# Hybrid decoder step on 8 cores: two neighbouring 1 MiB weight units brought by one 2 MiB transfer with 16 KiB rows

## The chip, the cores and the metric

The kernel runs on all 8 cores of one Trainium2 chip. Each core has TensorE (PE in the profile), VectorE (DVE), ScalarE (ACT), GpSimd (POOL) and SyncE (SP), which only issues transfers here, and 16 DMA engines. The metric is the device time in microseconds of the slowest core. Every core reads the whole of the weights from its own copies in HBM and works on its own tokens; the cores exchange nothing.

## What is computed

One layer of a decoder with two head groups, for a prompt of 16 meta and 512 other tokens and for 8 sample tokens, in float32. Each core has 64 tokens of the prompt (with a window of 128 before them) and one sample token. Cut to what matters here:

```python
hn = rms_norm(hp, norm1_g)
bg, cg, xc, q, k, v = project(hn, w_in)                  # 2048 x 4608
u = cg * xc
cy = short_conv(pad(u), conv_w)
ao = attn_prompt(rope(q), rope(k), v, sinks)             # window 128
hp = hp + merge_groups(bg, cy, ao, conv_g, attn_g, w_out)   # 2048 x 2048
hp = hp + swiglu(rms_norm(hp, norm2_g), w_gate, w_up, w_down)  # 2048 x 5632, twice, and 5632 x 2048
y = rms_norm(hp, final_norm_g)
```

The weights are 184 MiB for a core. They dwarf everything else that it reads or writes.

## The kernel before

**Units.** The weights are cut on the host into 184 units of 1 MiB: 128 partitions x 2048 floats, which are four tiles of 128 rows (of the contraction) x 512 columns. Units 0 to 35 are `w_in` (0 to 3 keys and values, 4 to 11 queries, 12 to 35 the convolution's), 36 to 51 `w_out`, 52 to 139 gate and up by turns of four, 140 to 183 `w_down`. In HBM a unit has rows of 8 KiB at a pitch of `ROW` = 2176 floats.

**What happens to a unit.** SyncE brings it into `raw[:, n % 10, :]`, one of ten buffers, with one transfer (line 385), and its landing counts up a semaphore of that buffer, `raw_in[n % 10]`. ScalarE copies it to `w_hi` (four buffers) in a form rounded for TensorE (`hi`, line 637). VectorE makes the residue `w_lo` = raw - w_hi of 1664 columns (line 854), GpSimd that of the other 384 (line 1128). TensorE then multiplies for each of the four tiles: w_hi by the high part of the activations, w_lo by the high part, w_hi by the low part (lines 418 to 420), 12 matmuls a unit (24 for units 0 to 3, which serve window and block). Its last matmul counts up `unit_done`.

**Order.** Each engine's program is written out by hand as a loop over n, with other work called at fixed n. ScalarE and VectorE split the activations between the first units (`x_high`, `x_low`, four tiles ahead of each of units 1 to 3). VectorE then sums the squares of x at n = 4 (line 1042) and runs `keys_values` at n = 7, ahead of its residue of unit 8. At n = 43 to 57 come the residual and the second norm. In `w_down`, `residual2(2)` stands on VectorE behind the residue of unit 175 and `square_h2(2)` on ScalarE behind unit 176.

**Transfers.** SyncE waits at line 380, from unit 10 on, until `unit_done` tells that unit n - 10 is done, since it uses that buffer, and issues the transfer. Units 0 and 175 to 183 are `FINE`: they come in four parts with 2 KiB rows, each with a semaphore of its own, and are handled by parts. The first four units have the four parts of `x_t` issued ahead of them; the tables follow unit 4, `x_blk` unit 12.

Of the kernel before, what the change touches and what calls it, by code (L numbers as in the profile page):

```python
# [29 lines left out]
P = 128  # L30
# [4 lines left out]
CONV = 1024  # L35
# [24 lines left out]
KT = D_MODEL // P  # L60
# [3 lines left out]
CHUNK = 512  # L64
UK = 4
UNIT = UK * CHUNK
ROW = UNIT + 128
KV_DIM = N_KV * HEAD
RAW = 10
SPLIT = 4  # L70
# [17 lines left out]
FINE = (0, *range(LAST - 8, U_END))  # L88
POOL_TILE = 1
X_ORDER = 12  # L90


Y_DVE, Y_ACT = slice(0, 1280), slice(1280, D_MODEL)
# [34 lines left out]
    return n + (UK - 2) * fine_before(n) + ((1, 1, 2, 3)[k] if n in FINE else 1)  # L128


class Semaphores:

    def __init__(self, sem):

        self.xt_in = [sem(f"xt_in{i}") for i in range(KT // UK)]
        self.x_blk_in = sem("x_blk_in")
        self.raw_in = [sem(f"raw_in{i}") for i in range(RAW)]
        self.part_in = {n: [sem(f"part_in{n}_{k}") for k in range(UK)] for n in FINE}
        self.par_in = sem("par_in")
        self.tab_in = sem("tab_in")  # L140
        self.ident_in = sem("ident_in")
        self.state_in = sem("state_in")
        self.kc_in = sem("kc_in")
        self.vc_in = sem("vc_in")
        self.gf_in = sem("gf_in")

        self.hi_made = sem("hi_made")
        self.lo_made = sem("lo_made")
        self.lo_pool = sem("lo_pool")
        self.unit_done = sem("unit_done")  # L150

        self.ones_made = sem("ones_made")
        self.pads_zeroed = sem("pads_zeroed")
        self.state_placed = sem("state_placed")

        self.x_hi = sem("x_hi")
        self.x_lo = sem("x_lo")
        self.x_squared = sem("x_squared")
        self.x_summed = sem("x_summed")
        self.ss1_done = sem("ss1_done")  # L160
        self.root1_made = sem("root1_made")
        self.rstd1_made = sem("rstd1_made")

        self.k_roped = sem("k_roped")
        self.v_made = sem("v_made")
        self.k_turned = sem("k_turned")
        self.kt_copied = sem("kt_copied")
        self.q_roped = sem("q_roped")
        self.q_turned = sem("q_turned")
        self.qt_copied = sem("qt_copied")  # L170
        self.scores_done = sem("scores_done")
        self.neg_max_made = sem("neg_max_made")
        self.exp_made = sem("exp_made")
        self.prob_made = sem("prob_made")
        self.prob_turned = sem("prob_turned")
        self.pt_copied = sem("pt_copied")
        self.values_done = sem("values_done")

        self.s_scores_done = sem("s_scores_done")
        self.s_neg_max_made = sem("s_neg_max_made")  # L180
        self.s_exp_made = sem("s_exp_made")
        self.s_prob_made = sem("s_prob_made")
        self.s_prob_turned = sem("s_prob_turned")
        self.s_pt_copied = sem("s_pt_copied")
        self.s_values_done = sem("s_values_done")

        self.c_copied = sem("c_copied")
        self.u_made = sem("u_made")
        self.u_turned = sem("u_turned")
        self.u_placed = sem("u_placed")  # L190
        self.cy_made = sem("cy_made")
        self.b_copied = sem("b_copied")
        self.b_turned = sem("b_turned")
        self.yc_made = sem("yc_made")

        self.ao_copied = sem("ao_copied")
        self.ao_squared = sem("ao_squared")
        self.yc_squared = sem("yc_squared")
        self.ssa_done = sem("ssa_done")
        self.ssc_done = sem("ssc_done")  # L200
        self.roota_made = sem("roota_made")
        self.rootc_made = sem("rootc_made")
        self.mo_hi = sem("mo_hi")
        self.mo_lo = sem("mo_lo")

        self.h1_made = sem("h1_made")
        self.h1_turned = sem("h1_turned")
        self.h1_squared = sem("h1_squared")
        self.hn2_hi = sem("hn2_hi")
        self.hn2_lo = sem("hn2_lo")  # L210
        self.ss2_made = sem("ss2_made")
        self.root2_made = sem("root2_made")
        self.rstd2_made = sem("rstd2_made")

        self.silu_made = sem("silu_made")
        self.f_made = sem("f_made")
        self.f_turned = sem("f_turned")
        self.f_hi = sem("f_hi")
        self.f_lo = sem("f_lo")
        self.h2_made = sem("h2_made")  # L220
        self.h2_squared = sem("h2_squared")
        self.ssf_made = sem("ssf_made")
        self.rootf_made = sem("rootf_made")
        self.rstdf_made = sem("rstdf_made")
        self.yg_made = sem("yg_made")
        self.y_made = sem("y_made")
        self.y_made_act = sem("y_made_act")

        self.dve_step = sem("dve_step")
        self.pool_step = sem("pool_step")  # L230

        self.stored = sem("stored")
        self.y_stored = sem("y_stored")


def build(nc, t):

    ctx = ExitStack()
    with ctx:
# [96 lines left out]
        s = Semaphores(lambda name: ctx.enter_context(nc.semaphore(name)))  # L336
        block = ctx.enter_context(nc.Block())

        def unit_src(n):
            if n < U_OUT:  # L340
                return t["w_in"][n, :, 0:UNIT]
            if n < U_FF:
                return t["w_out"][n - U_OUT, :, 0:UNIT]
            if n < U_DOWN:
                return t["w_ff"][n - U_FF, :, 0:UNIT]
            return t["w_down"][n - U_DOWN, :, 0:UNIT]

        def chunk(c):
            return slice(CHUNK * c, CHUNK * c + CHUNK)
# [21 lines left out]
        @block.sync  # L371
        def _(sp):

            for n in range(U_END):
                if n < KT // UK:

                    four = slice(UK * n, UK * n + UK)
                    sp.dma_start(x_t[:, four, :], t["x_t"][:, four, :]).then_inc(s.xt_in[n], 16)
                if n >= RAW:
                    sp.wait_ge(s.unit_done, n - RAW + 1)  # L380
                if n in FINE:
                    for k in range(UK):
                        sp.dma_start(raw[:, n % RAW, k_part(k)], unit_src(n)[:, k_part(k)]).then_inc(s.part_in[n][k], 16)
                else:
                    sp.dma_start(raw[:, n % RAW, :], unit_src(n)).then_inc(s.raw_in[n % RAW], 16)
                if n == KT // UK:
                    sp.dma_start(tab[:, :], t["tab"]).then_inc(s.tab_in, 16)
                    sp.dma_start(ident[:, :], t["ident"]).then_inc(s.ident_in, 16)
                    sp.dma_start(kc[:, :, 0:WINDOW], t["kc"]).then_inc(s.kc_in, 16)
                    sp.dma_start(vc[:, :], t["vc"]).then_inc(s.vc_in, 16)  # L390
                    sp.dma_start(state[:, :, :], t["state"]).then_inc(s.state_in, 16)
                if n == X_ORDER:
                    sp.dma_start(x_blk[0:OWN, :], t["x_blk"][0:OWN, :]).then_inc(s.x_blk_in, 16)
                    sp.dma_start(x_blk[OWN:BLK, :], t["x_blk"][OWN:BLK, :]).then_inc(s.x_blk_in, 16)

            sp.wait_ge(s.y_made, 1)
            store(sp, Y_DVE)
            sp.wait_ge(s.y_stored, 4 * 16)
# [222 lines left out]
        def _(act):  # L621
            act.dma_start(par[:, :], t["par"]).then_inc(s.par_in, 16)

            def hi(n):

                if n >= SPLIT:
                    act.wait_ge(s.unit_done, n - SPLIT + 1)
                if n in FINE:
                    for k in range(UK):
                        if n == 0:  # L630
                            x_high(k)
                        act.wait_ge(s.part_in[n][k], 16)
                        act.activation(w_hi[:, n % SPLIT, k_part(k)], raw[:, n % RAW, k_part(k)], ACT.Copy  # L633
                                       ).then_inc(s.hi_made, 1)
                    return
                act.wait_ge(s.raw_in[n % RAW], 16 * ((n - sum(f % RAW == n % RAW for f in FINE if f < n)) // RAW + 1))
                act.activation(w_hi[:, n % SPLIT, :], raw[:, n % RAW, :], ACT.Copy).then_inc(s.hi_made, 1)  # L637

            def x_high(k):
# [556 lines left out]
def units(w):  # L1196

    rows, cols = w.shape
    w = w.reshape(rows // (UK * P), UK, P, cols // CHUNK, CHUNK).transpose(3, 0, 2, 1, 4).reshape(-1, P, UNIT)
    return np.concatenate([w, np.zeros((w.shape[0], P, ROW - UNIT), np.float32)], axis=2)  # L1200


def by_feature(g):
# [4 lines left out]
def lay_out(a):  # L1208
# [4 lines left out]
    kv0 = q0 + ATTN  # L1213
    conv = np.arange(3 * CONV).reshape(3, 2, CHUNK)[[1, 2, 0]].transpose(1, 0, 2).reshape(-1)
    cols = np.concatenate([np.arange(kv0, kv0 + 2 * KV_DIM), q0 + pairs, conv])
    w_in = units(a["w_in"][0][:, cols])
    w_out = units(a["w_out"][0][np.concatenate([CONV + pairs, np.arange(CONV)])])
    gate, up = (units(a[n][0]).reshape(FF_ROUNDS, 1, KT // UK, P, ROW) for n in ("w_gate", "w_up"))
    w_ff = np.concatenate([gate, up], axis=1).reshape(-1, P, ROW)
    w_down = units(a["w_down"][0])  # L1220

    sinks = a["attn_sinks"][0]
    sink_rows = np.repeat(sinks.reshape(N_KV * HP, 2).T, OWN, axis=0)
# [77 lines left out]
```

## Time and profile before

| | |
|---|---|
| median of 3 runs | 627.64 us (626.53 to 629.22) |
| profiled execution, its own time | 627.16 us |
| its slowest core's span | core 2, 625.6 us |
| spans of the eight cores | 618.2 to 625.6 us |
| mean granted TensorE clock | 0.977 to 0.990 |
| busy: PE, DVE, ACT, POOL | 89%, 73%, 64%, 76% of the span |
| read from HBM by the core | 196.17 MB |
| transferred, mean | 316 GB/s over the span |

The profile follows one execution. Its own time is the span plus what lies around it. A matmul's record includes time in which the next one already runs, so PE's busy share overstates how near it is to its limit. "Idle before" in a row is the engine's idle time ahead of that instruction, and the name behind `<-` is what ended it. SPq is SyncE, which does nothing but issue and wait.

### The profile page before, as it was taken

To read this page: it belongs to the slowest core of one execution; us is meant where nothing else is said; L and a number is where in the kernel's file an instruction comes from. 1 tells how busy PE (TensorE), PEld (TensorE's weight loads), DVE (VectorE), ACT (ScalarE), POOL (GpSimd) and SP (SyncE) were. 2 spreads that over 40 slices of the span, in tenths; PEclk is the share of its full clock that TensorE was granted. 3 is DMA by queue.
4 is the path that set the end of the run, shared out by engine and by line. 5 is a ranking of instruction groups with operands and counts; after the bars stand their busy time and mean duration, and the time that the engine had idled before them with its cause. 6 is when DMAs were issued, how large, how long until landed. Compare 5 with 4: busy or idle time off the path is not lost.

```text
span 625.6 us, 7864 instructions; the slowest of 8 cores (618.2 to 625.6 us)
## 1 busy us (share of the span) xinstructions
PE 559.6 (89%) x2450; PEld 324.7 (52%) x2450; DVE 454.4 (73%) x361; ACT 401.2 (64%) x358; POOL 476.4 (76%) x219
## 2 busy tenths in 40 slices
PE   3897998899899999998999999899898998989693
PEld 2564565566456565654545555455454544545352
DVE  3999979979689998656666666656666665576961
ACT  4664668776588776666666666666666656667742
POOL 2762673977798399888888888988888887898750
PEclk9898999999899999999999999999999999999988
DMA  8999999999999999999999999999999999999921
GB/s 226 327 332 310 312 329 340 337 337 335 331 320 338 336 314 347 335 339 337 330 340 334 340 335 337 339 321 340 340 342 337 339 323 338 340 336 314 307 102 34
DMA packets 33042, 197.90 MB, mean 316 GB/s; under 512 B 4012, under 2 KB 4678, under 8 KB 10596
## 3 DMA queue, kind: packets, MB, share of 16 engines
q1 hardware_dynamic: 32408, 195.93, 94.2%
q0 software_dynamic: 368, 1.23, 0.6%
q8 instruction: 21, 0.34, 0.2%
q10 hardware_dynamic: 226, 0.24, 0.1%
q14 instruction: 19, 0.16, 0.1%
HBM read 196.17 MB, written 1.21 MB: 316 GB/s over the span
## 4 chain that ended last, share of the span: by engine, by line
PE 37%; DMA 36%; DVE 11%; ACT 6%; issue 6%; POOL 1%; SPq 0%; DVEq 0%; ACTq 0%; POOLq 0%
DMA raw<-w_ff_in 19%; DMA raw<-w_down_in 15%; PE bank L418 12%; PE bank L419 12%; PE bank L420 12%; DVE w_lo L854 6%; ACT w_hi L637 4%; DMA raw<-w_in_in 2%; POOL w_lo L1128 1%; DVE mo_lo L872 1%; DVE w_lo L849 1%; DVE rot L883 1%; PE bank L426 1%; DVE h L1027 0%; ACT mo_hi L652 0%
## 5 line engine op out<-in xcount | busy, mean ns | idle before, releaser
L1128 POOL TENSOR_TENSOR w_lo<-raw,w_hi 128x384 fp32r<-128x384 f32 (+1 forms) x184 | 445.5, 2431 | 126.9 <-ACT w_hi L637 108.6
L854 DVE TENSOR_TENSOR w_lo<-raw,w_hi 128x1664 fp32r<-128x1664 f32 x174 | 353.2, 2043 | 136.4 <-ACT w_hi L637 135.4
L637 ACT ACTIVATE w_hi<-raw 128x2048 fp32r<-128x2048 f32 x174 | 332.4, 1916 | 154.6 <-DMA raw<-w_ff_in 81.2
L418 PE MATMUL bank<-w_hi,hn_hi 128*67 128x512 f32 x352 | 139.3, 396 | 6.4 <-DVE w_lo L854 5.8
L419 PE MATMUL bank<-w_lo,hn_hi 128*67 128x512 f32 x352 | 138.5, 394 | 0.0
L420 PE MATMUL bank<-w_hi,hn_lo 128*67 128x512 f32 x352 | 138.3, 393 | 0.0
L418 PE MATMUL bank<-w_hi,x_hi 128*67 128x512 f32 (+1 forms) x160 | 66.3, 414 | 22.3 <-DVE w_lo L854 12.1
L418 PE MATMUL bank<-w_hi,f_hi 128*67 128x512 f32 x176 | 71.1, 404 | 14.3 <-DVE w_lo L854 8.3
L418 PEld LDWEIGHTS bank<-w_hi,hn_hi 128*67 128x67 f32 x352 | 48.3, 137 | 48.9 <-issue 19.4
L419 PE MATMUL bank<-w_lo,f_hi 128*67 128x512 f32 x176 | 70.2, 399 | 0.0
L420 PE MATMUL bank<-w_hi,f_lo 128*67 128x512 f32 x176 | 70.1, 398 | 0.0
L420 PEld LDWEIGHTS bank<-w_hi,hn_lo 128*67 128x67 f32 x352 | 48.3, 137 | 32.9
L419 PE MATMUL bank<-w_lo,x_hi 128*67 128x512 f32 (+1 forms) x160 | 65.2, 407 | 0.0
L420 PE MATMUL bank<-w_hi,x_lo 128*67 128x512 f32 (+1 forms) x160 | 65.1, 407 | 0.0
L419 PEld LDWEIGHTS bank<-w_lo,hn_hi 128*67 128x67 f32 x352 | 48.3, 137 | 28.7
L418 PEld LDWEIGHTS bank<-w_hi,f_hi 128*67 128x67 f32 x176 | 24.5, 139 | 40.5 <-issue 27.0
L418 PEld LDWEIGHTS bank<-w_hi,x_hi 128*67 128x67 f32 (+1 forms) x160 | 23.9, 149 | 38.4 <-issue 26.1
L420 PEld LDWEIGHTS bank<-w_hi,f_lo 128*67 128x67 f32 x176 | 24.6, 140 | 17.0 <-issue 1.0
L419 PEld LDWEIGHTS bank<-w_lo,f_hi 128*67 128x67 f32 x176 | 24.7, 140 | 13.9 <-issue 0.8
L420 PEld LDWEIGHTS bank<-w_hi,x_lo 128*67 128x67 f32 (+1 forms) x160 | 23.8, 149 | 15.2 <-issue 1.6
L419 PEld LDWEIGHTS bank<-w_lo,x_hi 128*67 128x67 f32 (+1 forms) x160 | 24.0, 150 | 13.6 <-issue 1.4
L849 DVE TENSOR_TENSOR w_lo<-raw,w_hi 128x512 fp32r<-128x512 f32 x30 | 25.7, 907 | 5.0 <-ACT w_hi L633 4.9
(147 smaller groups left out, 338.2 us busy)
## 6 DMA issues: line engine op xcount, KB each, us to landing
raw<-w_ff_in SPq DMA_DIRECT2D x88, 1024.0 KB, 23.5
raw<-w_in_in SPq DMA_DIRECT2D x35, 1024.0 KB, 20.9
raw<-w_down_in SPq DMA_DIRECT2D x35, 1024.0 KB, 24.4
raw<-w_out_in SPq DMA_DIRECT2D x16, 1024.0 KB, 13.8
raw<-w_down_in SPq DMA_DIRECT2D x36, 256.0 KB, 11.4
x_t<-x_t_in SPq DMA_DIRECT2D x4, 390.0 KB, 10.9
raw<-w_in_in SPq DMA_DIRECT2D x4, 256.0 KB, 7.9
g_fin<-g_fin_in POOLq DMA_DIRECT2D x1, 536.0 KB, 10.9
```

Source lines behind the costliest of these rows:

```text
L418: mm(out, hi, w[0], start=first and k == 0, stop=False)
L419: mm(out, hi, w[1], start=False, stop=False)
L420: done = mm(out, lo, w[0], start=False, stop=last and k == UK - 1)
L426: done = pe.transpose(o, src[0:rows, P * i:P * i + P], ident[0:rows, 0:rows])
L637: act.activation(w_hi[:, n % SPLIT, :], raw[:, n % RAW, :], ACT.Copy).then_inc(s.hi_made, 1)
L849: dve.tensor_tensor(w_lo[:, n % RAW, k_part(k)], raw[:, n % RAW, k_part(k)], w_hi[:, n % SPLIT, k_part(k)].bitcast(F32), ALU.subtract).the ...
L854: dve.tensor_tensor(w_lo[:, n % RAW, 0:N_DVE], raw[:, n % RAW, 0:N_DVE], w_hi[:, n % SPLIT, 0:N_DVE].bitcast(F32), ALU.subtract).then_inc( ...
L872: dve.scalar_tensor_tensor(out=out[:, i, :], in0=src[:, i, :], scalar=gain(at, i), in1=hi[:, i, :].bitcast(F32), op0=ALU.mult, op1=ALU.sub ...
L883: dve.scalar_tensor_tensor(out=rot[0:rows, i, 0:n, :], in0=x[a], scalar=rstd[0:rows, col:col + 1], in1=turn, op0=ALU.mult, op1=ALU.mult).t ...
L1128: pool.tensor_tensor(w_lo[:, n % RAW, cols], raw[:, n % RAW, cols], w_hi[:, n % SPLIT, cols].bitcast(F32), ALU.subtract).then_inc(s.lo_poo ...
```

## The change

Two successive units, an even one and the next, lie side by side in HBM: rows of 16 KiB at a pitch of `ROW` = 4224 floats. Units 2 to 173 (`PAIRED`) come in pairs. SyncE passes over the even unit (but for `x_t`'s part, if one is due) and at the odd one waits for the odd one's buffer; then it issues one transfer of 2 MiB into the two neighbouring buffers. `raw_in` has five semaphores, one for each pair of buffers, and both units of a pair wait for the same count. Unit 1, unit 174 and the fine units are brought as before, from halves of the wider rows. The tables and `x_blk` are issued behind the odd unit (5 and 13). The engines' other work and its order are the same.

```diff
-ROW = UNIT + 128
+ROW = 2 * UNIT + 128
...
+PAIRED = range(2, min(f for f in FINE if f) // 2 * 2)
...
+def landed_at(n):
+
+    pair = n % RAW // 2
+    firsts = [f for f in range(n + 1) if f not in FINE and (f not in PAIRED or f % 2 == 0)]
+    return pair, 16 * sum(f % RAW // 2 == pair for f in firsts)
...
-        self.raw_in = [sem(f"raw_in{i}") for i in range(RAW)]
+        self.raw_in = [sem(f"raw_in{i}") for i in range(RAW // 2)]
...
+        def unit_src(n, count=1):
+
+            name, at = (("w_in", 0) if n < U_OUT else ("w_out", U_OUT) if n < U_FF else
+                        ("w_ff", U_FF) if n < U_DOWN else ("w_down", U_DOWN))
+            col = UNIT * ((n - at) % 2)
+            return t[name][(n - at) // 2, :, col:col + UNIT * count]
...
+                if n in PAIRED and n % 2 == 0:
+                    continue
                 if n >= RAW:
                     sp.wait_ge(s.unit_done, n - RAW + 1)
-                if n in FINE:
+                if n in PAIRED:
+                    slot = (n - 1) % RAW
+                    sp.dma_start(raw[:, slot:slot + 2, :].rearrange("p a n -> p (a n)"), unit_src(n - 1, 2)
+                                 ).then_inc(s.raw_in[slot // 2], 16)
+                elif n in FINE:
...
-                    sp.dma_start(raw[:, n % RAW, :], unit_src(n)).then_inc(s.raw_in[n % RAW], 16)
-                if n == KT // UK:
+                    sp.dma_start(raw[:, n % RAW, :], unit_src(n)).then_inc(s.raw_in[landed_at(n)[0]], 16)
+                if n == KT // UK + 1:
...
-                if n == X_ORDER:
+                if n == X_ORDER + 1:
...
-                act.wait_ge(s.raw_in[n % RAW], 16 * ((n - sum(f % RAW == n % RAW for f in FINE if f < n)) // RAW + 1))
+                pair, count = landed_at(n)
+                act.wait_ge(s.raw_in[pair], count)
```

The order on SyncE's queue at the start, where `x_t` and the first units are issued, before:

```order
1 L378 DMA x_t<-x_t_in 128x780
2 L383 DMA raw<-w_in_in 128x512 x4
3 L378 DMA x_t<-x_t_in 128x780
4 L385 DMA raw<-w_in_in 128x2048
5 L378 DMA x_t<-x_t_in 128x780
6 L385 DMA raw<-w_in_in 128x2048
7 L378 DMA x_t<-x_t_in 128x780
8 L385 DMA raw<-w_in_in 128x2048 x2
9 L387 DMA tab<-tab_in 128x320
```

and in the changed kernel:

```order
1 L386 DMA x_t<-x_t_in 128x780
2 L397 DMA raw<-w_in_in 128x512 x4
3 L386 DMA x_t<-x_t_in 128x780
4 L399 DMA raw<-w_in_in 128x2048
5 L386 DMA x_t<-x_t_in 128x780 x2
6 L393 DMA raw<-w_in_in 128x4096 x2
7 L401 DMA tab<-tab_in 128x320
```

The last part of `x_t` moved ahead of unit 2; unit 2 comes with unit 3, and unit 4 with unit 5 ahead of the tables.

On the same queue, from `x_blk` through the end of the plain units, before (each of these rows waits for `unit_done`):

```order
17 L394 DMA x_blk<-x_blk_in 3x2048
18 L385 DMA raw<-w_in_in 128x2048 [waits unit_done] x23
19 L385 DMA raw<-w_out_in 128x2048 [waits unit_done] x16
20 L385 DMA raw<-w_ff_in 128x2048 [waits unit_done] x88
21 L385 DMA raw<-w_down_in 128x2048 [waits unit_done] x35
```

and in the changed kernel:

```order
15 L408 DMA x_blk<-x_blk_in 3x2048
16 L393 DMA raw<-w_in_in 128x4096 [waits unit_done] x11
17 L393 DMA raw<-w_out_in 128x4096 [waits unit_done] x8
18 L393 DMA raw<-w_ff_in 128x4096 [waits unit_done] x44
19 L393 DMA raw<-w_down_in 128x4096 [waits unit_done] x17
20 L399 DMA raw<-w_down_in 128x2048 [waits unit_done]
```

162 waits and issues became 81, each for the odd unit's buffer, with unit 174 alone behind them.

ScalarE's queue at the first units, before:

```order
12 L642 ACTIVATE x_hi<-x_t,par 128x195 [waits xt_in2] x4
13 L637 ACTIVATE w_hi<-raw 128x2048 [waits raw_in2]
14 L642 ACTIVATE x_hi<-x_t,par 128x195 [waits xt_in3] x4
15 L637 ACTIVATE w_hi<-raw 128x2048 [waits raw_in3]
16 L637 ACTIVATE w_hi<-raw 128x2048 [waits unit_done,raw_in4]
```

and in the changed kernel:

```order
12 L657 ACTIVATE x_hi<-x_t,par 128x195 [waits xt_in2] x4
13 L652 ACTIVATE w_hi<-raw 128x2048 [waits raw_in1]
14 L657 ACTIVATE x_hi<-x_t,par 128x195 [waits xt_in3] x4
15 L652 ACTIVATE w_hi<-raw 128x2048 [waits raw_in1]
16 L652 ACTIVATE w_hi<-raw 128x2048 [waits unit_done,raw_in2] x2
```

No instruction moved on ScalarE; the copies of units 2 and 3 now wait for one semaphore, that of their pair.

## Rows read from the trace of the kernel before

**Rows 1.** Spans and mean granted clock of the cores.

```profile
core 2: 625.6 us, clock 0.980
core 5: 624.3 us, clock 0.977
```

**Rows 2.** Busy time by stretches: each engine's us and instructions, clock, DMA share, GB/s.

```profile
20.00:24.00 4.00, 4.00 (x12) 2.65 (x12) 4.00 (x5) 3.30 (x5) 3.15 (x4) 0.60 0.98 337
...
250.00:550.00 300.00, 277.55 (x1191) 155.70 (x1190) 192.52 (x120) 191.37 (x118) 257.70 (x96) 1.00 1.00 336
...
250.00:550.00 300.00, 281.50 (x1208) 158.15 (x1206) 196.05 (x121) 191.87 (x120) 260.04 (x97) 1.00 1.00 337
```

**Rows 3.** The page's DMA issues: count, size, median us from issue to landing.

```profile
raw<-w_ff_in SPq DMA_DIRECT2D x88, 1024.0 KB, 23.5
```

**Rows 4.** SyncE's waits: us in total, times, longest.

```profile
SPq L380 <- PE bank L420: 462.3, 165, 8.1
...
SPq L398 <- DMA y_out<-x_blk: 3.4, 1, 3.4
```

**Rows 5.** Stretch 578 to 598 us (fine units), core 0 and core 7, as rows 2.

```profile
578.00:598.00 20.00, 16.57 (x72) 9.38 (x71) 18.14 (x20) 13.70 (x25) 13.74 (x7) 1.00 0.96 300
...
578.00:598.00 20.00, 15.85 (x61) 8.56 (x59) 19.48 (x21) 15.76 (x28) 16.80 (x8) 0.91 0.97 309
```

**Rows 6.** Two single issues in w_down, core 2: start, and landing of the first.

```profile
L385 SPq DMA_DIRECT2D raw<-w_down_in x1: 328/328/328, 481.9 to 481.9; - x1
...
DMA to landing us min/median/max: 23.3/23.3/23.3
...
L385 SPq DMA_DIRECT2D raw<-w_down_in x1: 327/327/327, 512.3 to 512.3; - x1
```

**Rows 7.** Timeline, core 2, the unit landed at 505.2: start, us, engine, line.

```profile
505.23 1.92 ACT L637 ACTIVATE w_hi<-raw 128x2048 fp32r<-128x2048 f32 x1 [1.59 <-DMA raw<-w_down_in]
...
507.25 1.89 DVE L854 TENSOR_TENSOR w_lo<-raw,w_hi 128x1664 fp32r<-128x1664 f32 x1 [1.61 <-ACT w_hi L637]
...
507.29 2.72 POOL L1128 TENSOR_TENSOR w_lo<-raw,w_hi 128x384 fp32r<-128x384 f32 x1 [0.78 <-ACT w_hi L637]
```

**Rows 8.** Timeline of ScalarE and VectorE at the start, core 2 (first, second, last).

```profile
20.11 1.91 ACT L637 ACTIVATE w_hi<-raw 128x2048 fp32r<-128x2048 f32 x1 [1.13 <-DMA raw<-w_in_in]
...
24.68 1.92 ACT L637 ACTIVATE w_hi<-raw 128x2048 fp32r<-128x2048 f32 x1 [1.26 <-DMA raw<-w_in_in]
...
23.65 1.88 DVE L854 TENSOR_TENSOR w_lo<-raw,w_hi 128x1664 fp32r<-128x1664 f32 x1
...
25.45 3.41 DVE L860 SCALAR_TENSOR_TENSOR x_lo<-x_t,par,x_hi 128x195 fp32r<-128x195 f32 x4
...
39.48 6.31 DVE L854 TENSOR_TENSOR w_lo<-raw,w_hi 128x1664 fp32r<-128x1664 f32 x3
```

**Rows 9.** Single issues of units 49 and 51, core 2, and landing of unit 49.

```profile
L385 SPq DMA_DIRECT2D raw<-w_out_in x1: 327/327/327, 163.9 to 163.9; - x1
...
DMA to landing us min/median/max: 13.3/13.3/13.3
...
L385 SPq DMA_DIRECT2D raw<-w_out_in x1: 328/328/328, 174.1 to 174.1; - x1
```

**Rows 10.** The same two issues on core 5.

```profile
L385 SPq DMA_DIRECT2D raw<-w_out_in x1: 328/328/328, 166.6 to 166.6; - x1
...
DMA to landing us min/median/max: 11.5/11.5/11.5
...
L385 SPq DMA_DIRECT2D raw<-w_out_in x1: 328/328/328, 176.8 to 176.8; - x1
```

**Rows 11.** Chain that ended last, in the tail, core 2: start, us, what.

```profile
586.50 7.77 POOL w_lo L1128
```

**Rows 12.** Timeline of the tail, core 2, VectorE and PE.

```profile
585.23 7.91 DVE L849 TENSOR_TENSOR w_lo<-raw,w_hi 128x512 fp32r<-128x512 f32 x13
...
594.40 0.67 PE L418 MATMUL bank<-w_hi,f_hi 128*67 128x512 f32 x1 [4.71 <-POOL w_lo L1128]
```

More of the change, by code:

```diff
@@ L337, in build @@
         block = ctx.enter_context(nc.Block())
[L339 to L346, printed above, removed]
+        def unit_src(n, count=1):
[3 more added lines that the diff above has]
+            return t[name][(n - at) // 2, :, col:col + UNIT * count]
         def chunk(c):
@@ L1199, in units, with pairs_of @@
     w = w.reshape(rows // (UK * P), UK, P, cols // CHUNK, CHUNK).transpose(3, 0, 2, 1, 4).reshape(-1, P, UNIT)
-    return np.concatenate([w, np.zeros((w.shape[0], P, ROW - UNIT), np.float32)], axis=2)
+    return w
+def pairs_of(w):
+    w = w.reshape(-1, 2, P, UNIT).transpose(0, 2, 1, 3).reshape(-1, P, 2 * UNIT)
+    return np.concatenate([w, np.zeros((w.shape[0], P, ROW - 2 * UNIT), np.float32)], axis=2)
 def by_feature(g):
@@ L1215, in lay_out @@
     cols = np.concatenate([np.arange(kv0, kv0 + 2 * KV_DIM), q0 + pairs, conv])
[L1216 to L1220, printed above, removed]
+    w_in = pairs_of(units(a["w_in"][0][:, cols]))
+    w_out = pairs_of(units(a["w_out"][0][np.concatenate([CONV + pairs, np.arange(CONV)])]))
+    gate, up = (units(a[n][0]).reshape(FF_ROUNDS, 1, KT // UK, P, UNIT) for n in ("w_gate", "w_up"))
+    w_ff = pairs_of(np.concatenate([gate, up], axis=1).reshape(-1, P, UNIT))
+    w_down = pairs_of(units(a["w_down"][0]))
     sinks = a["attn_sinks"][0]
```

## The prediction

> **What bounds the kernel now.** I read the spans of the cores first: core 2 ends last, at 625.6 us, and core 5 stands at 624.3 [rows 1]. This execution took 627.16 us, so 1.56 us lie outside the span; the median of the three runs is 627.64, 0.5 us higher. I add to 627.16.
>
> Next the busy time by stretches. From 250 to 550 us the DMA share is 1.00 and each core gets 335 to 337 GB/s, all eight alike [rows 2]; 1 MiB at 336 GB/s is 3.12 us. PE's 1191 matmuls take 277.55 us of busy time there, 0.233 us each, and a unit has 12: 2.8 us. So a unit costs PE less than it costs the transfer, and the transfers set the pace. The issues say that a unit needs 23.5 us from issue to landing [rows 3], 7.5 units of 3.12 us: a deep queue, whose fixed cost per transfer is hidden. SyncE waits for free buffers, 165 times, 462.3 us together [rows 4]. It is to be read as a full queue, not as a loss. What can move the time is therefore (a) the rate of the engines while they run, (b) any moment at which the queue runs dry, (c) the tail behind the last landing.
>
> **(a) The rate.** 172 units (86 pairs) change from 8 KiB to 16 KiB rows; unit 0, units 175 to 183 (2 KiB rows) and units 1 and 174 stay. No row of before has 16 KiB. The nearest rows are those with short ones: from 578 to 598 us, where 2 KiB rows run, the eight cores get 306 GB/s on average at shares of 0.90 to 0.98 (first and last of the eight in [rows 5]). Divided core by core by the share, that is 319 GB/s. One of 16 engines then needs 411 ns for four 2 KiB rows and 390 ns for one 8 KiB row (336 GB/s): 21 ns for three more packets, 7 ns a packet. Without the division it is 429 ns, 13 ns a packet. The pair saves four packets per engine and unit: 4 x 7 x 172 = 4.8 us; by the upper price 8.9 us. The lower end is zero, if the memory and not the engine sets the 336 GB/s; and, since longer rows could also meet more often in the memory, 4.8 us of loss is the end below nothing. I take 4.8 us of gain, because the 2 KiB rows are the only ones here that differ in length alone.
>
> Weighed against this: the eight cores have the same rate within 0.6% [rows 2], as a shared limit would make it. The Trainium skill (HBM Reference, Specifications) gives each of two cores that share a memory about 358 GB/s; 336 is 94% of it, and by that rule the rate term would be nearly nothing, which is a rival below. The page DMA: Bandwidth & Descriptors (Anatomy of one DMA) also charges about 2.0 us for each transfer; taken in series, 86 transfers fewer would give an estimate of 172 us. The trace speaks against it: landings 3.12 us apart leave no room for such a charge beside the bytes.
>
> **(b) The queue.** Two effects. First, a pair is issued when its second buffer is free, so its first unit goes out later. Second, the first unit can be used only when the second has landed. In steady state, a unit issued at 481.9 us landed 23.3 us later, at 505.2, and its buffer was free again at 512.3, when the issue of ten units later went out [rows 6]: 7.1 us, made of ScalarE's 1.92, VectorE's 1.89 (GpSimd 2.72 beside it) [rows 7] and PE. In a pair the second unit is done 2.8 us later, 9.9 us after the landing. Four other pairs, 25 us of transfers, are in flight meanwhile: no loss. ScalarE's wait for data before each unit (1.59 us in its row) becomes a longer one before every second.
>
> The start is different. Unit 2 now lands with unit 3. ScalarE's copy of unit 2 started at 20.11 and that of unit 3 at 24.68 [rows 8], so unit 2 starts near 24.7; the bytes ahead are the same, as x_t's last part only moves ahead of unit 2. VectorE's residue of unit 2, at 23.65, starts at 26.6, when ScalarE is done: 2.95 us later. VectorE then works without a pause to 45.8: x_low of the last four tiles, two residues, the reduction of the squares, three residues, and then keys_values, which queues ahead of the residue of unit 8, for which PE waits. So all of that comes 2.9 us late. PE has some 3 us more idle time ahead of unit 2; in the like pause before unit 1 its granted clock fell to a mean of 0.60 from 20 to 24 us [rows 2], 1.2 GHz for much of it, which costs some 1.6 us. I count nothing for that: VectorE is later than PE at keys_values. From there to unit 50 the engines and not the landings lead, so PE stays 2.9 us behind.
>
> That costs nothing while transfers are queued. The thinnest place is where w_out ends. On core 2 unit 49 was issued at 163.9 and landed 13.3 us later, at 177.2; unit 51 was issued at 174.1 [rows 9]. The pair (50, 51) can go only at the latter time, 2.9 us late: 177.0, 0.2 us ahead of the landing of all that was queued. On core 5 the numbers are 166.6 + 11.5 = 178.1 and 176.8 [rows 10]; the pair goes at 179.7, 1.6 us after the queue is empty. A new transfer into an empty queue needs time to start: the y store at the end waits 3.4 us [rows 4], of which its 320 KB take 1.0, so 2.4 us for start and end together; zero and 2.4 are the ends, I take 1.2. Idle time: 1.0 us on core 2, 2.8 on core 5. The 50 units before that place have earned 50/172 of the rate gain, 1.4 us, but the issue there hangs on PE, so this share is lost again.
>
> **(c) The tail.** SyncE's last issues and all fine units are as before, but unit 173 has unit 172 ahead of it on ScalarE: 2 x 1.92 = 3.84 us after the landing instead of 3.12 unit 174 can start, 0.7 us late. PE comes to unit 174 some 2.5 us late, but it later waits 4.71 us for one residue of GpSimd (7.77 us long [rows 11]), beside VectorE's run of 7.91 us at 585.23; its next matmul takes 0.67 us [rows 12]. Its lateness vanishes in that wait; 0.7 us is left. If that wait went, the tail would be limited by PE and the 2.5 us would count.
>
> **Sum.** Core 2: 625.6 - 4.8 + 1.4 + 1.0 + 0.7 = 623.9. Core 5: 624.3 - 4.8 + 1.4 + 2.8 + 0.7 = 624.4. The slower one, with 1.56 us, gives 626.0 us: a rate gain, mostly given back by a queue that runs dry once. The fewer issues of SyncE (86 less) cost or give nothing, as it waits at each.
>
> **Rivals.**
> 1. The memory sets the rate (the equal rates speak for it, the slower 2 KiB rows against it). Then no rate term: core 5 gives 624.3 + 2.8 + 0.7 + 1.56 = 629.4, core 2 628.9. Within 0.5% too. The same follows if the engines cut a 16 KiB row into two packets, so that the change does not do what it says.
> 2. Faster: a packet costs the upper 13 ns, and the queue does not run dry, as PE makes up its delay before unit 50. 8.9 us of gain and 0.7 of loss: 627.16 - 8.2 = 619.0; with the price of 10 ns and half of the dry time, near 622.
> 3. Slower: the dry queue is deeper. The mechanism is PE's lateness at unit 41, on which pair (50, 51) waits. If the slow clock at the start counts as well (2.9 + 1.6 = 4.5 us late) and a start takes 2.4 us, core 5 idles 176.8 + 4.5 + 2.4 - 178.1 = 5.6 us, and engines ahead of the slowest idle longer. With no rate gain: 624.3 + 5.6 + 0.7 + 1.56 = 632.2. It decides once the pair's issue plus start is later than unit 49's landing by some 3 us and the rate gives nothing. A loss of rate by 4.8 us leads to the same side, near 634.
>
> **Chances.** The forecast 0.36, rival 1 0.15, rival 2 0.26, rival 3 0.23. About 0.5% (3.1 us) is what a measurement of this kernel tells from no change, so faster means below 624.5 and slower above 630.8. Forecast and rival 1 spread over the lower and upper edge by a little; they give together same 0.45, faster 0.04, slower 0.02; in all faster 0.30, same 0.45, slower 0.25. For the range I leave out the far ends of rivals 2 and 3: 619.5 to 633.5.
>
> **What would show it.** Packets of 16 KiB, some 11,000 of them, and over 336 GB/s from 250 to 550 us (339 by 7 ns, 336 by rival 1). Unit 2's copy on ScalarE near 24.7, keys_values near 49. A DMA share below 0.95 in a stretch of 10 us between 165 and 190 us, more on core 5, and 1.00 elsewhere. ScalarE's waits for data half as many and longer. GpSimd's long residue in the tail and PE's wait behind it. The forecast is wrong if the rate moves by over 1.5% either way, or if the delay of the start is gone by unit 40.

## The result and the profile after

| | before | after |
|---|---|---|
| median of 5 runs | 628.3 us (626.53 to 629.76) | 638.6 us (631.01 to 639.83) |
| profiled execution, its own time | 627.16 us | 631.01 us |
| slowest core's span | core 2, 625.6 us | core 1, 629.5 us |
| mean of the eight spans | 622.3 us | 628.3 us |

The ratio is 1.0137, with a 95% interval of 1.0089 to 1.0185. In four of the five runs after the change two or four cores had a mean granted clock of 0.87 to 0.94 and took 6 to 10 us longer, so the table's medians are not to be subtracted, and the ratio includes three of these runs. A second measurement (first experiment) gave 1.0100 [1.0065, 1.0135]. By the bound of 0.5% the kernel became slower. The size is about 6 us: 1.0100 of 621.75 us is 6.2, and the mean of the eight spans rose by 6.0. The forecast was 626.0 us, no change.

Spans of three cores after, which answer to [rows 1]:

```profile
core 1: 629.5 us, clock 0.979
core 2: 626.2 us, clock 0.976
core 5: 628.3 us, clock 0.982
```

Core 2, on which most of the prediction was read, lost 0.6 us; core 5 lost 4.0 and core 1, at 621.7 us before, lost 7.8. Before, core 2 was the outlier. That matters below.

The page's head, before and then after, and the issues after show what was done:

```profile
DMA packets 33042, 197.90 MB, mean 316 GB/s; under 512 B 4012, under 2 KB 4678, under 8 KB 10596
```

```profile
DMA packets 20657, 197.89 MB, mean 314 GB/s; under 512 B 2636, under 2 KB 3302, under 8 KB 9220
...
raw<-w_ff_in SPq DMA_DIRECT2D x44, 2048.0 KB, 21.1
...
raw<-w_out_in SPq DMA_DIRECT2D x8, 2048.0 KB, 11.8
```

Packets of 8 KiB and more went from 33042 - 10596 = 22,446 to 20657 - 9220 = 11,437. The engines thus took a row of 16 KiB as one packet: 86 pairs of 128 rows are 11,008 packets where before there were 22,016 of 8 KiB. A pair needs 21.1 us from issue to landing, less than one unit did before (23.5 [rows 3]), since it is issued later.

The rate, core 2 after, columns as in [rows 2]: the stretch of 40 to 200 us, then one of 10 us, then the steady one.

```profile
40.00:200.00 160.00, 146.09 (x699) 87.00 (x698) 140.63 (x139) 109.73 (x128) 117.05 (x65) 0.98 0.98 319
...
170.00:180.00 10.00, 10.00 (x52) 6.18 (x51) 6.57 (x7) 5.92 (x5) 8.81 (x5) 0.88 0.91 279
...
250.00:550.00 300.00, 279.32 (x1200) 160.30 (x1199) 213.49 (x119) 187.71 (x118) 257.04 (x97) 0.99 1.00 338
```

The same first stretch before, core 2:

```profile
40.00:200.00 160.00, 147.02 (x705) 88.46 (x704) 141.33 (x143) 110.41 (x130) 113.40 (x66) 0.97 1.00 329
```

From 250 to 550 us the mean of the eight cores rose from 335.9 to 337.5 GB/s: 0.5% in this pair of traces, the gain of the long rows or of their layout (taken apart below). From 40 to 200 us it fell from 329.6 to 319.5, and there 160 us x 10.1 / 329.6 = 4.9 us were lost. Most of the loss sits in stretches in which the DMA share falls, and in the 10 or 20 us behind each. One was expected, at 170 to 180 us. Another was not; here core 5, before and then after:

```profile
140.00:150.00 10.00, 10.00 (x48) 6.02 (x47) 8.20 (x11) 7.44 (x18) 7.48 (x4) 1.00 0.99 334
...
170.00:180.00 10.00, 10.00 (x52) 6.24 (x51) 6.55 (x7) 5.99 (x5) 8.79 (x6) 0.89 0.95 306
```

```profile
140.00:150.00 10.00, 10.00 (x48) 6.05 (x47) 7.85 (x9) 7.38 (x16) 7.48 (x4) 1.00 0.86 287
...
170.00:180.00 10.00, 10.00 (x52) 6.23 (x51) 6.55 (x7) 5.91 (x5) 8.79 (x5) 0.88 0.89 269
```

The rest is in the tail. The timeline of core 5 before, VectorE, GpSimd and the last PE wait (core 5's counterpart of [rows 11, 12]):

```profile
577.34 1.89 DVE L854 TENSOR_TENSOR w_lo<-raw,w_hi 128x1664 fp32r<-128x1664 f32 x1 [1.41 <-ACT w_hi L637]
...
577.38 6.13 POOL L1128 TENSOR_TENSOR w_lo<-raw,w_hi 128x384 fp32r<-128x384 f32 x3 [0.58 <-ACT w_hi L637]
...
592.81 0.66 PE L418 MATMUL bank<-w_hi,f_hi 128*67 128x512 f32 x1 [2.90 <-POOL w_lo L1128]
```

And after:

```profile
574.58 7.14 DVE L869 TENSOR_TENSOR w_lo<-raw,w_hi 128x1664 fp32r<-128x1664 f32 x3 [1.80 <-ACT w_hi L652]
...
574.62 11.39 POOL L1143 TENSOR_TENSOR w_lo<-raw,w_hi 128x384 fp32r<-128x384 f32 x5 [0.96 <-ACT w_hi L652]
...
597.12 0.66 PE L432 MATMUL bank<-w_hi,f_hi 128*67 128x512 f32 x1 [4.70 <-POOL w_lo L1143]
```

Before, each residue of 1664 columns stands alone with idle time ahead of it (unit 174's is shown). After, those of the pair and of unit 174 run one into the other, and PE waits 4.70 us in place of 2.90. On core 5 the last weights landed at 604.1 us before (issued at 594.0, 10.1 us later) and at 605.3 after (593.7 + 11.6); the end came 20.2 us behind that before and 23.0 after. The mean over the eight cores is 18.8 before and 21.9 after: 3.1 us more tail.

The two losses and the gain close the account of the cores' mean: 4.9 + 3.1, less 370 us x 0.4% = 1.5 for the higher rate from 200 to 570 us (334.8 to 336.2 GB/s), are 6.5 us; the mean of the spans rose by 6.0.

### The profile page after: what moved, and what is told of

Same layout as the page of the kernel before. It is cut to its first block, busy times and chain, and to the rows that moved or that the text cites. A ratio compares the mean times of both kernels' runs of the same rounds, so it can differ in the third digit from the quotient of the medians.

```text
span 629.5 us, 7696 instructions; the slowest of 8 cores (626.2 to 629.5 us)
## 1 busy us (share of the span) xinstructions
PE 559.4 (89%) x2450; PEld 326.2 (52%) x2450; DVE 473.3 (75%) x361; ACT 394.4 (63%) x358; POOL 480.5 (76%) x219
## 2 busy tenths in 40 slices
DMA packets 20657, 197.89 MB, mean 314 GB/s; under 512 B 2636, under 2 KB 3302, under 8 KB 9220
## 4 chain that ended last, share of the span: by engine, by line
DMA 39%; PE 32%; DVE 13%; ACT 7%; issue 6%; POOL 1%; SPq 1%; DVEq 0%; ACTq 0%; POOLq 0%
DMA raw<-w_ff_in 24%; PE bank L432 11%; PE bank L433 10%; PE bank L434 10%; DMA raw<-w_down_in 10%; DVE w_lo L869 7%; DMA raw<-w_in_in 6%; ACT w_hi L652 5%; POOL w_lo L1143 1%; DVE w_lo L864 1%; DVE mo_lo L887 1%; PE bank L440 1%; DVE rot L898 1%; DVE f_tok L1030 0%; SPq L397 0%
## 5 line engine op out<-in xcount | busy, mean ns | idle before, releaser
L869 DVE TENSOR_TENSOR w_lo<-raw,w_hi 128x1664 fp32r<-128x1664 f32 x174 | 375.3, 2180 | 124.5 <-ACT w_hi L652 123.4
L652 ACT ACTIVATE w_hi<-raw 128x2048 fp32r<-128x2048 f32 x174 | 327.3, 1910 | 169.1 <-DMA raw<-w_ff_in 95.3
L864 DVE TENSOR_TENSOR w_lo<-raw,w_hi 128x512 fp32r<-128x512 f32 x30 | 27.2, 959 | 4.5 <-ACT w_hi L647 4.4
## 6 DMA issues: line engine op xcount, KB each, us to landing
raw<-w_ff_in SPq DMA_DIRECT2D x44, 2048.0 KB, 21.1
```

The lines of the kernel that those rows point to most:

```text
L864: dve.tensor_tensor(w_lo[:, n % RAW, k_part(k)], raw[:, n % RAW, k_part(k)], w_hi[:, n % SPLIT, k_part(k)].bitcast(F32), ALU.subtract).the ...
L869: dve.tensor_tensor(w_lo[:, n % RAW, 0:N_DVE], raw[:, n % RAW, 0:N_DVE], w_hi[:, n % SPLIT, 0:N_DVE].bitcast(F32), ALU.subtract).then_inc( ...
```

## The experiments

A pair differs from two single units in four ways: it is issued late (when the second buffer is free), it lands as one, its rows have 16 KiB, and the host's layout has another pitch. Pairs stand at the start, in the middle and ahead of the tail. Each kernel below has some of these differences in some of these places. The ratios are to the kernel before on the same chip, with the 95% interval.

**The changed kernel again**, for a base on the chip of the next three. No edit.

> The changed kernel once more, beside the three that follow and on their chip. Theory A (a queue that runs dry between 120 and 190 us, since pairs are issued late and land together, and a rate gain of the 16 KiB rows that gives back part): near 631 us in a run with all cores at a clock near 0.98, 4 us above before, and more wherever two or four cores have a lower granted clock. Theory B (the time comes from the 2 MiB transfers and their rows themselves): the same, so this run is the yardstick only.

Measured: 1.0100 [1.0065, 1.0135], medians 627.93 and 621.75 us. From 250 to 550 us the eight cores have 341.5 GB/s on average. Slower, by 6 us: more than the first rival's 629.4 / 627.16 = 1.0036, and more than a queue dry for a microsecond or two would give.

**Late issue alone.** Units 2 to 173 go out in pairs, as two transfers of 1 MiB in 8 KiB rows, each with its own landing; the tables and `x_blk` follow the odd unit, as in the changed kernel. From the kernel before:

```diff
+PAIRED = range(2, 174)
...
+                if n in PAIRED and n % 2 == 0:
+                    continue
...
+                if n in PAIRED:
+                    for m in (n - 1, n):
+                        sp.dma_start(raw[:, m % RAW, :], unit_src(m)).then_inc(s.raw_in[m % RAW], 16)
```

> Late issue alone: rows of 8 KiB, transfers of 1 MiB with a semaphore each, but both of a pair are issued when the second's buffer is free. Theory A: no delay at the start, the queue at 120 to 190 us is thinner by one unit: 1 to 2 us above before, some 629 us, with a DMA share of 0.9 to 0.97 from 170 to 180 us. Theory B (2 MiB transfers and long rows cost): no difference from before.

Measured: 1.0020 [0.9985, 1.0056]. A small cost or none; the interval allows up to 3.5 us. Yet the eight cores' DMA share from 170 to 180 us has a mean of 0.80 in its profile, where it is 0.98 in the kernel before and 0.90 to 0.97 in four kernels below that have nothing paired before unit 60.

**Common landing alone.** Every transfer as before; only ScalarE, ahead of an even unit, waits for the odd one's landing too.

```diff
-                act.wait_ge(s.raw_in[n % RAW], ...)
+                for m in ((n, n + 1) if n in PAIRED and n % 2 == 0 else (n,)):
+                    act.wait_ge(s.raw_in[m % RAW], ...)
```

> Common landing alone: 1 MiB transfers issued as before, but ScalarE takes up the even unit of a pair only when the odd one has landed too. Theory A: PE is 2.9 us late from unit 2 on and the queue at 120 to 190 us thinner by as much: 1 to 3 us above before, 628 to 630 us, the tail some 2 us longer. Theory B: as before.

Measured: 1.0114 [1.0078, 1.0149], 7.1 us, where at most 3 were expected. This one wait, with no change in any transfer, costs all that the whole change costs. It is the main cause. In the timeline of its core 5 PE's wait in the tail is there too:

```profile
596.39 0.67 PE L421 MATMUL bank<-w_hi,f_hi 128*67 128x512 f32 x1 [4.69 <-POOL w_lo L1132]
```

**Late issue and common landing**, both edits, 8 KiB rows: the changed kernel without its rows and layout.

> Late issue and common landing, with 1 MiB transfers and rows of 8 KiB: the changed kernel without its long rows. Theory A: the losses of the changed kernel without its rate gain (its units took 3.11 us each where those of before took 3.14, from the 80th to the 160th MiB, so 4 us over 172 units): 635 us, ratio 1.012 or more. Theory B: as before, 627 to 629 us.

Measured: 1.0142 [1.0090, 1.0195], the sum of the two parts (1.0020 and 1.0114). Against the changed kernel's 1.0100 on the same chip the rows and layout give back 0.4%, 2.6 us; the rate from 250 to 550 us is 338.8 GB/s here and 341.5 there. The intervals of the two ratios overlap, so the size is rough.

Next, where. From the changed kernel, with `PAIRED` narrowed, and a landing semaphore for each buffer:

```diff
-PAIRED = range(2, min(f for f in FINE if f) // 2 * 2)
+PAIRED = range(4, 174)
...
+    def key(f):
+        return (f - f % 2 if f in PAIRED else f) % RAW
```

> The changed kernel, but units 2 and 3 come singly; pairs are units 4 to 173. If PE's delay of 3 us at unit 2 is what thins the queue at 120 to 190 us: 2 us better than the changed kernel, ratio near 1.007, and PE's lateness at the issue of pair (50, 51) near nothing. If the common landing costs elsewhere (in the middle or the tail), the ratio stays at 1.010.

Measured: 1.0082 [1.0054, 1.0109]. Without the first pair most of the loss is still there: the start's delay is not the whole of it. How much the first pair costs this run does not tell, as its interval holds both of the expected values, 1.007 and 1.010.

**Pairs 2 to 163**, the tail's five pairs left out, with the same landing semaphores:

```diff
-PAIRED = range(2, min(f for f in FINE if f) // 2 * 2)
+PAIRED = range(2, 164)
```

> The changed kernel, but units 164 to 173 come singly, so that no pair stands close ahead of the tail. Theory: GpSimd's two residues of 2.7 us behind each other, and VectorE's beside them, carry a delay of 2 to 3 us from the last pair into the fine units, after which VectorE's longer run keeps GpSimd's residue waiting for 7.8 instead of 6.0 us; with the pairs' end ten units earlier the tail is as before and the time 3.5 us less than the changed kernel's: ratio 1.005. Rival (the tail's 4 us are the 2 MiB transfers' own lateness on the slowest DMA engine): 1.010 still.

Measured: 1.0037 [1.0014, 1.0060]. The tail's pairs are worth 0.6% against the 1.0100 of the other chip. On this chip the kernel with pairs from 4 to 173 has 1.0082, so they are worth 0.45% even beside a kernel without the first pair. PE waits for GpSimd in the tail as long as 4.7 us on one core alone, where the changed kernel does so on seven; on the others it is 2.9 us at most, as here on core 2:

```profile
586.81 0.67 PE L434 MATMUL bank<-w_hi,f_hi 128*67 128x512 f32 x1 [2.91 <-POOL w_lo L1145]
```

**Pairs 60 to 163 alone**, neither start nor tail, again with these semaphores:

```diff
-PAIRED = range(2, min(f for f in FINE if f) // 2 * 2)
+PAIRED = range(60, 164)
```

> Pairs only from unit 60 to unit 163: neither the start, nor the thin queue, nor the tail has one. Theory (the losses are there and nowhere else, the long rows gain 3.3 us over 172 units): 104 units gain 2 us, ratio 0.997, below before. Rival (pairs also cost in the even middle, by the wait for the second's landing): 1.002 or more.

Measured: 0.9944 [0.9923, 0.9966], medians 614.63 and 617.91 us. This beats both kernels, and by more than the expected 0.997. Its windows, core 2:

```profile
170.00:180.00 10.00, 10.00 (x45) 5.80 (x44) 7.79 (x9) 9.74 (x7) 10.00 (x5) 1.00 0.98 327
...
250.00:550.00 300.00, 284.65 (x1227) 164.33 (x1226) 220.30 (x123) 191.60 (x121) 262.48 (x100) 0.99 1.00 343
```

**The layout alone**: the wide pitch, no pair at all (`PAIRED = range(2, 2)`), so 8 KiB rows out of rows twice as wide.

> The layout in HBM alone: units side by side at a row pitch of 16.5 KiB, every transfer of 1 MiB with rows of 8 KiB issued and waited for as before. If the rate gain comes from the longer rows of a transfer: as before, ratio 1.000 within 0.002, 250 to 550 us at 336 to 338 GB/s like before. If it comes from the layout: 0.995.

Measured: 0.9973 [0.9953, 0.9994], between the two expected values. The rate from 250 to 550 us is 340.1 GB/s, against 342.8 to 343.4 in the three kernels above, which have the same layout on the same chip and 16 KiB rows. The kernels with the old layout and 8 KiB rows, on another chip, have 340.0 to 340.6. The higher rate thus comes with the rows. Whether the layout gives a little elsewhere stays open, as the interval only just leaves out 1: by its middle value it could be about half of the 0.56% above.

Last, the common landing by places, on the kernel before with its own transfers: the edit of the common landing, in three ranges, one for each kernel.

```diff
+PAIRED = range(164, 174)
```

> Common landing for units 164 to 173 alone; all else as before (rows, transfers, issues). If the last pairs make the tail longer through GpSimd's and VectorE's residues: 3 to 4 us above before, ratio 1.005 or 1.006, and GpSimd's long residue in the tail at 7.8 us on most cores. Rival (the tail of the changed kernel came from its 2 MiB transfers or late issues): 1.000.

Measured: 1.0075 [1.0047, 1.0103], 4.6 us. Five common landings at the end, nothing else. On core 5 the last three residues of 1664 and the last five of GpSimd run one into the other, as in the changed kernel, and PE's wait is 4.7 us on all eight cores. Chain and timeline:

```profile
577.99 7.77 POOL w_lo L1132
```

```profile
563.37 7.14 DVE L858 TENSOR_TENSOR w_lo<-raw,w_hi 128x1664 fp32r<-128x1664 f32 x3 [1.52 <-ACT w_hi L641]
...
563.41 11.38 POOL L1132 TENSOR_TENSOR w_lo<-raw,w_hi 128x384 fp32r<-128x384 f32 x5 [0.68 <-ACT w_hi L641]
...
585.89 0.67 PE L421 MATMUL bank<-w_hi,f_hi 128*67 128x512 f32 x1 [4.68 <-POOL w_lo L1132]
```

```diff
+PAIRED = range(2, 4)
```

> Common landing for the pair of units 2 and 3 alone. It is the prediction's start term by itself: PE and VectorE's keys_values 2.9 us late, and through a thinner queue at 170 us 1 to 2 us on the whole: ratio 1.002. If nothing is to be seen, the delay is absorbed: 1.000, with keys_values near 49 us in its trace all the same.

Measured: 1.0041 [1.0008, 1.0074], 2.5 us, from one wait at 20 us. Core 2, from 170 to 180 us (0.75 of the engines' time busy, 250 GB/s; the mean of the eight cores is 0.82):

```profile
170.00:180.00 10.00, 9.57 (x47) 5.99 (x48) 7.00 (x5) 5.91 (x6) 8.79 (x5) 0.83 0.75 250
```

```diff
+PAIRED = range(4, 60)
```

> Common landing for units 4 to 59 alone. Theory: PE waits for the second of a pair between 45 and 140 us, so frees buffers late ahead of the place where the queue is thin: 2 to 3 us, ratio 1.003 to 1.005. With e12 and e13 this should make up the 1.0114 of common landing throughout. Rival (the middle, units 60 to 163, carries a part): these three sum to less than 1.008.

Measured: 1.0041 [1.0014, 1.0068], 2.5 us. Core 4, where the same 10 us are worst (the mean of the eight is 0.77):

```profile
170.00:180.00 10.00, 10.00 (x54) 6.27 (x53) 6.55 (x7) 7.36 (x5) 8.80 (x6) 0.94 0.64 197
```

The bytes account for both. From 40 to 200 us these two kernels get 325.6 and 325.1 GB/s as a mean of the eight cores; the two kernels of this chip that have no early pair get 331.8 (common landing from unit 164) and 332.0 (the last experiment below). Over 160 us that is 3.0 and 3.3 us of transfers, beside 2.5 us measured.

The three parts together make 1.57%, more than the 1.14% of all pairs at once. Both are within what the intervals allow. Start and early pairs also thin the same queue, so it may be that they do not add up fully; no run has just these two together.

**Late issue and common landing in the middle**, units 60 to 163, two 1 MiB transfers, old layout: the edits of both, with

```diff
+PAIRED = range(60, 164)
```

> Late issue and common landing for units 60 to 163 with 1 MiB transfers, rows of 8 KiB and the layout of before: the kernel with pairs from 60 to 163 without its long rows and layout. Theory: the middle has slack for both, 1.000; then its 0.9944 is all rows and layout. Rival: the middle costs too, 1.002 or more, and the rows gain more than they showed.

Measured: 0.9997 [0.9971, 1.0023]. In the middle both together cost nothing that can be measured. Beside the 0.9944 of the same range with 16 KiB rows and the new layout that is 0.53%, 3.3 us for 104 units, measured on two chips. The windows of this kernel, core 2, against those of the 16 KiB one above (340 and 343 GB/s):

```profile
250.00:550.00 300.00, 280.93 (x1213) 161.27 (x1212) 216.85 (x122) 189.76 (x120) 259.01 (x98) 0.99 0.99 340
```

## Why the prediction was wrong

It said 626.0 us: 4.8 of gain, mostly given back. Core 2 was to end at 623.9 and core 5 at 624.4; they ended at 626.2 and 628.3.

**(a) The rate: right in kind, size half to all of the forecast.** 7 ns a packet meant 339 GB/s from 250 to 550 us. Measured: 337.5 beside 335.9 in the two traces of the result, about half of that gain; 341.5 beside 338.8, and 343 beside 340, in like kernels elsewhere, about all of it: 0.5 to 0.9%. Over 172 units at 3.12 us that is 2.6 to 4.8 us. The price per packet had come from rows of 2 KiB, so that it nearly held for 16 KiB was not to be counted on. The rival of a memory that gives no more at 336 GB/s falls. The Trainium skill (HBM Reference, Specifications) puts each of two streaming cores at about 358 GB/s; 343 is 96% of it, so this rule did not stand in the way of a small gain.

**(b) The queue: first steps right, the lateness at its end right on core 2 and wrong on core 5, sum wrong.** Unit 2's residue was to start at 26.6. The timeline of core 2 after:

```profile
25.14 1.92 ACT L652 ACTIVATE w_hi<-raw 128x2048 fp32r<-128x2048 f32 x1 [5.85 <-DMA raw<-w_in_in]
...
27.16 1.89 DVE L869 TENSOR_TENSOR w_lo<-raw,w_hi 128x1664 fp32r<-128x1664 f32 x1 [3.96 <-ACT w_hi L652]
```

3.5 us late [rows 8], of which the landing itself was 0.46 late. The issue of pair (50, 51) was to go at 177.0 on core 2 and at 179.7 on core 5. It went at 177.3 and at 177.2. Here are the pair ahead of it and the pair itself, core 2 and then core 5:

```profile
L393 SPq DMA_DIRECT2D raw<-w_out_in x1: 328/328/328, 167.2 to 167.2; - x1
...
DMA to landing us min/median/max: 11.1/11.1/11.1
...
L393 SPq DMA_DIRECT2D raw<-w_out_in x1: 327/327/327, 177.3 to 177.3; - x1
```

```profile
L393 SPq DMA_DIRECT2D raw<-w_out_in x1: 328/328/328, 167.0 to 167.0; - x1
...
DMA to landing us min/median/max: 12.3/12.3/12.3
...
L393 SPq DMA_DIRECT2D raw<-w_out_in x1: 328/328/328, 177.2 to 177.2; - x1
```

So PE's 2.9 us did not simply carry on to unit 41: beside the issue of unit 51 before, the pair is 3.2 us late on core 2 and 0.4 on core 5 [rows 9, 10], and from 0.4 to 4.7 us, 2.5 in the mean, over the eight cores. And the last queued landing is at 178.3 and 179.3, behind the issue on both cores. By the prediction's own measure, with 1.2 us for a start, the engines would idle 0.2 us on core 2 and not at all on core 5.

Yet the DMA share of those 10 us is 0.91 and 0.89. The step that failed is the sentence that all this costs nothing while transfers are queued, and that the queue runs dry once, for 1.0 or 2.8 us. I measured the reserve by the time of the last landing in the queue, and the runs show that this overstates it. At 140 to 150 us the next pair was issued 2.4 to 4.3 us before the last queued one had landed, on every core; the share was already 0.90 on average over the cores, where it had been 1.00, and at 170 to 180 us it was 0.89. The loss from 40 to 200 us was 4.9 us. That engines which are done with their part of the last transfer stand idle until the next is issued would explain it; it is argued, as no view here shows the single engines. My own sentence in the third rival, that engines ahead of the slowest idle longer, says this and had no term.

With it fell the price of nothing for the common landing of the early pairs. I priced it by the steady state in w_down [rows 6], where four pairs are in flight and where it is indeed free (0.9997 for units 60 to 163). But, as the prediction itself says, from the start to unit 50 the compute engines and not the landings lead, and there a unit that becomes usable late puts them back: 0.41% for units 4 to 59, beside 0.41% for the first pair alone.

**(c) The tail: wrong, and the largest error.** The term was 0.7 us. It is 3.1 us in the two traces and 4.6 us (0.75%, interval 0.47 to 1.03%) with the common landing of the last five pairs alone. All the traces agree: in the six kernels whose last five pairs land together the end comes 21.9 to 23.4 us behind the last landing, as a mean of the eight cores, whether the transfers have 1 or 2 MiB; in the eight others it is 16.1 to 18.8 us. Two things were wrong in the term.

First, I took ScalarE as what carries the pair's second unit into unit 174: 3.84 us against 3.12. But it is the residues. One by one GpSimd takes 2.72 us and VectorE 1.89 beside it [rows 7]: GpSimd has 0.83 left when VectorE is done. Two units that are ready together show what happens when they queue, on core 5 after:

```profile
568.28 4.50 DVE L869 TENSOR_TENSOR w_lo<-raw,w_hi 128x1664 fp32r<-128x1664 f32 x2 [2.21 <-ACT w_hi L652]
...
568.32 5.34 POOL L1143 TENSOR_TENSOR w_lo<-raw,w_hi 128x384 fp32r<-128x384 f32 x2 [1.38 <-ACT w_hi L652]
```

5.34 us on GpSimd is 2.67 for each of the two, back to back, and VectorE's second takes 4.50 - 1.89 = 2.61, not 1.89. These fit turns: VectorE 1.89, GpSimd's remaining 0.83, VectorE, GpSimd. The Trainium skill (SBUF — State Buffer, SBUF: two separate sides) says of the port pair that these two engines share that it is an exclusive lock: a VectorE instruction with two inputs in SBUF and a GpSimd one that reads SBUF do not run together, whichever starts first has the pair for the whole instruction, and the other is blocked. These durations agree. So a pair's second unit has its residues 1.92 + 5.34 = 7.3 us after the common landing, where a single unit needs 1.92 + 2.72 = 4.6. It is ready some 2.6 us later, and unit 174's residues queue behind it; I had counted 0.7. In GpSimd's run of 11.39 us for five that delay meets unit 174 and the fine units.

Second, I said that PE's lateness vanishes in its wait of 4.71 us for GpSimd [rows 12], and left that wait as it was. I had read it on core 2 alone, where it was already as long as it gets. On the others it was 2.3 to 4.1 us before; after it is 4.7 on seven cores. GpSimd's first fine residue is held off while VectorE does its own one after another: 5.97 us on core 5 before, 7.76 after, by the chains of the two:

```profile
586.71 5.97 POOL w_lo L1128
```

```profile
589.22 7.76 POOL w_lo L1143
```

With residues behind time VectorE has more fine pieces ready at once, 13 in one run on core 5 after where it had 10, and in both traces GpSimd's residue ends 1.1 to 1.2 us after VectorE's run does:

```profile
585.43 6.10 DVE L849 TENSOR_TENSOR w_lo<-raw,w_hi 128x512 fp32r<-128x512 f32 x10
```

```profile
587.95 7.90 DVE L864 TENSOR_TENSOR w_lo<-raw,w_hi 128x512 fp32r<-128x512 f32 x13
```

Why GpSimd gets no turn between two of these short instructions, where it got one between two long residues, no run here shows. The longer wait costs PE up to 2.4 us on each core that was not at it before. It fits this that core 2 lost least and that the slowest core is now another.

**The rivals.** The nearest was the third, 632.2 us, a deeper dry queue. Its place was right and about half of the loss; its price came from no rate gain, and there is one. The tail, which decides together with it, was in none of the cases.

What stays open: why the queue is dry at 140 to 150 us with the late issue alone too (309 GB/s on average there) while that kernel's time is barely longer, how the early cost divides between landing and issue, and why core 5 had made up most of its delay by 177 us. Not all of these parts ran on one chip.

## What to carry to other kernels

A common landing is free only where landings lead; where the engines lead (a start, a stretch with other work) or where nothing follows (a tail), it makes two units due at once, and the price in this tail was that of the slowest engine behind it taking two in a row. Read a queue's reserve by its share of busy time in short stretches, not by when its last transfer lands, and read a tail, and a lateness, on all cores before calling a wait long enough to hide something. So make transfers large in the middle alone: pairs for units 60 to 163 only, with the layout that they need, are 0.56% faster than the kernel before (0.9944 [0.9923, 0.9966]), where pairs everywhere are 1.0% slower.

## What the runs showed of the hardware that I had not expected

- Rows of 16 KiB in place of 8 KiB out of the same layout, all eight cores reading: 343 GB/s a core in place of 340, at a DMA share of 1.00 in both.
- VectorE's 1664-column residue takes 1.89 us if it begins first and 2.6 if it follows upon one of GpSimd's; GpSimd's 512-column one, 6.0 us while VectorE runs 10 residues of 512 columns without a pause and 7.8 us while it runs 13 (some 0.6 us each).
- One wait that grows by some 5 us at 20 us from the start (the first pair's landing, 1.0041) is still seen 150 us later: from 170 to 180 us the cores' mean DMA share is 0.82, where it is 0.91 in the kernel of the same chip whose only common landings are the last five.
